# First keys and values summed block by block, two-tile evictions, and a reordered set of loads in a transformer block

## The diff under test

The key and value products of chunk 0 are summed as each modulation block comes (kv_block). Chunk 0's keys and first queries, and the context's keys, are evicted two tiles at a time (pair_main, pair_tail). Loads of the context, of x and of wq start after other blocks, and the m1f buffers change places. The norm product (hat) is always on VectorE. Scores get an earlier priority (ABIAS), and the scheduler counts VectorE as slower while GpSimd is busy (SHARE). The ring of gate weights has 6 buffers in place of 8. Of the 32 dots, 28 run before the end of the units (8 before), on up to 4 buffers. The loads of the residual (xacc) wait until w_out has landed. In the second norm the product is on VectorE, and the modulation on ScalarE or VectorE.

```diff
-ABIAS = 0
+ABIAS = 20
 TABPEN = 90
+SHARE = 1.6
...
-        def cost(g, e):
+        def cost(g, e, t):
             ops = self.groups[g]
             c = 1.28 if swap(g, e) else 0.0
             if ops[0].alts:
-                return c + ops[0].alts[e][1]
+                c += ops[0].alts[e][1]
+                return c * SHARE if e == "dve" and ops[0].sb and free["pool"] > t + 0.3 else c
+            if e == "dve" and ops[0].sb and free["pool"] > t + 0.3:
+                c += (SHARE - 1) * sum(o.cost for o in ops)
...
-    m1f = [T.tile((OQ, OQ + 8192, OQ + 16384, OQ + 24576, kb(189.75), kb(197.75), kb(165.75), kb(137.75))[i], [128, 8, 2, 128], F32, "m1f%d" % i)
+    m1f = [T.tile((OQ, kb(197.75), kb(189.75), OQ + 24576, OQ + 8192, OQ + 16384, kb(165.75), kb(137.75))[i], [128, 8, 2, 128], F32, "m1f%d" % i)
...
-    sqn = [T.tile(kb(103.75 + i), [128, 512], BF16, "sqn%d" % i) for i in range(8)]
+    sqn = T.tile(kb(103.75), [128, 8, 512], BF16, "sqn")
...
+    pscr = []
+    for i in range(2):
+        o = kb((137.75, 149.75)[i])
+        pscr.append(dict(sq=T.tile(o, [128, 2, 512], BF16, "psq%d" % i), vb=T.tile(o + 2048, [128, 2, 512], BF16, "pvb%d" % i),
+                         sroot=T.tile(o + 4096, [128, 2, 512], F32, "psr%d" % i),
+                         t=T.tile((o + 8192, kb(165.75))[i], [128, 2, 512], F32, "pta%d" % i)))
...
+            q = nrm["sq"][:, k:k + 2, :n]
+            T.op(None, None, reads=[(self.sk, "x")], writes=[(nrm["q"], k)], sb=True, alts={
+                "act": (lambda e: e.activation(out=q, in_=src[:, k:k + 2, :], func=AF.Square), 0.2 + n / 625),
+                "dve": (lambda e: e.tensor_tensor(out=q, in0=src[:, k:k + 2, :], in1=src[:, k:k + 2, :], op=ALU.mult), 0.12 + n / 475)})
...
-            tt_any(src[:, k, :], src[:, k, :], r[:, :n], ALU.mult, [(self.sk, "x"), rk], [(self.sk, "h", k)], 0.1 + n / 420, 0.12 + n / 950)
+            T.op("pool" if self.pool else "dve", lambda e: e.tensor_tensor(out=src[:, k, :], in0=src[:, k, :], in1=r[:, :n], op=ALU.mult),
+                 reads=[(self.sk, "x"), rk], writes=[(self.sk, "h", k)], cost=1.45 if self.pool else 0.12 + n / 950, sb=True)
...
+    def kv_block(j):
+        wk = [("wkv",), ("hT0", j)]
+        for jj in range(2):
+            T.op("pe", lambda e, jj=jj: e.matmul(ps[jj], lhsT=wkv[:, j, jj * 128:(jj + 1) * 128], rhs=hT[0][:, j, :], start=(j == 0), stop=(j == 7)),
+                 reads=wk, writes=[PS(jj)], inc=False, cost=0.22)
+        for t in range(4):
+            vb = (2, 7)[t // 2]
+            T.op("pe", lambda e, t=t, vb=vb: e.matmul(ps[vb][:, (t % 2) * 256:(t % 2 + 1) * 256], lhsT=hT[0][:, j, t * 128:(t + 1) * 128],
+                                                      rhs=wkv[:, j, 256:512], start=(j == 0 and t % 2 == 0), stop=(j == 7 and t % 2 == 1)),
+                 reads=wk, writes=[PS(vb)], inc=(t == 3), cost=0.115)
...
         n0.mod(fb)
-    dma("sp", xst["c"][:], ctxd.rearrange("p (k n) -> p k n", k=8), ("xstc", "x"), "xstc", after=[("modab", 2)])
-    load_x(4, "h", ("modab", 2))
-    load_x(1, "b", ("modab", 3))
-    dma("pool", wq[0][:], kview(wqd[0]), ("wq0",), "wq0", after=[("modab", 4)])
+        kv_block(fb)
+    dma("sp", xst["c"][:], ctxd.rearrange("p (k n) -> p k n", k=8), ("xstc", "x"), "xstc", after=[("modab", 3)])
+    load_x(4, "h", ("modab", 5))
+    load_x(1, "b", ("modab", 5))
+    dma("pool", wq[0][:], kview(wqd[0]), ("wq0",), "wq0", after=[("modab", 5)])
...
+    def pair_main(w, mms, n, gci, ci, dst, dkeys):
+        i = pp["i"] % 2
+        pp["i"] += 1
+        sc, b = pscr[i], mms()
+        src = psall[:, b * 512:b * 512 + 2 * n].rearrange("p (a n) -> p a n", a=2)
+        bk = [PS(b + x) for x in range(w)]
+        T.op("act", lambda e: e.activation(out=sc["sq"][:, :, :n], in_=src, func=AF.Square), reads=bk, writes=[("psq%d" % i,)],
+             cost=0.2 + n / 625)
+        g = gcol[:, gci:gci + 1]
+        if ci is not None:
+            rope = ropeT[ci]
+            for cs, nm in ((1, "vb"), (0, "t")):
+                T.op("dve", lambda e, cs=cs, nm=nm: e.scalar_tensor_tensor(
+                    out=sc[nm][:, :, :n], in0=src, scalar=g, in1=rope[:, cs:cs + 1, :].to_broadcast([128, 2, n]), op0=ALU.mult, op1=ALU.mult),
+                    reads=bk + [("fcon",)] + rope_keys(ci, cs), writes=[("p%s%d" % ("vb" if cs else "ta", i),)], cost=0.22 + n / 475)
+        else:
+            T.op("dve", lambda e: e.tensor_scalar(out=sc["t"][:, :, :n], in0=src, scalar1=g, scalar2=None, op0=ALU.mult),
+                 reads=bk + [("fcon",)], writes=[("pta%d" % i,)], cost=0.15 + n / 475)
+        pair_tail()
+        pp["pend"] = (w, i, n, ci is not None, dst, dkeys)
...
+    def pair_tail():
+        if pp["pend"] is None:
+            return
+        w, i, n, rp, dst, dkeys = pp["pend"]
+        pp["pend"] = None
+        sc = pscr[i]
+
+        def spread(lhs, nm, key, b):
+            for a in range(2):
+                T.op("pe", lambda e, a=a: e.matmul(psall[:, b * 512 + a * n:b * 512 + (a + 1) * n], lhsT=lhs, rhs=sc[nm][:, a, :n],
+                                                   start=True, stop=True),
+                     reads=[("cmt",), key], writes=[PS(b + x) for x in range(w)], inc=(a == 1), cost=n / 2330)
+            return psall[:, b * 512:b * 512 + 2 * n].rearrange("p (a n) -> p a n", a=2), [PS(b + x) for x in range(w)]
+
+        s2, sk = spread(bones, "sq", ("psq%d" % i,), 3)
+        r2, rk = spread(permm, "vb", ("pvb%d" % i,), 5) if rp else (None, None)
+        sr, tk = ("psr%d" % i,), ("pta%d" % i,)
+        T.op("act", lambda e: e.activation(out=sc["sroot"][:, :, :n], in_=s2, func=AF.Ln, scale=1.0 / 64, bias=EPS),
+             reads=sk, writes=[sr], tab="ln", cost=0.2 + n / 625)
+        T.op("act", lambda e: e.activation(out=sc["sroot"][:, :, :n], in_=sc["sroot"][:, :, :n], func=AF.Exp, scale=-0.5),
+             reads=[sr], writes=[sr], cost=0.22 + n / 625)
+        if rp:
+            T.op("dve", lambda e: e.tensor_tensor(out=sc["t"][:, :, :n], in0=r2, in1=sc["t"][:, :, :n], op=ALU.add),
+                 reads=rk + [tk], writes=[tk], cost=0.18 + n / 475)
+        tt_any(dst, sc["t"][:, :, :n], sc["sroot"][:, :, :n], ALU.mult, [tk, sr], dkeys, 0.1 + n / 210, 0.12 + n / 450, 2.0)
...
+    def q_pair(ci, ti, b):
+        if qT[ci] is None:
+            qT[ci] = T.tile(OQ + 8192 * ci, [128, 8, 512], BF16, "qT%d" % ci)
+
+        def mms():
+            for a in range(2):
+                for j in range(8):
+                    T.op("pe", lambda e, a=a, j=j: e.matmul(ps[b + a], lhsT=wq[ti // 4][:, j, (ti % 4 + a) * 128:(ti % 4 + a + 1) * 128],
+                                                            rhs=hT[ci][:, j, :], start=(j == 0), stop=(j == 7)),
+                         reads=[("wq%d" % (ti // 4),), ("hT%d" % ci, j)], writes=[PS(b + a)], inc=(j == 7))
+            return b
+
+        pair_main(2, mms, 512, 0, ci, qT[ci][:, ti:ti + 2, :], [("qT%d" % ci, ti + a, x) for a in range(2) for x in range(4)])
...
-    for u in kv4(0):
-        u()
+    k_pair(0, 0, True)
+    v_unit(0, 0, 2)
+    v_unit(0, 1, 7)
     norm_front(nctx)
+    q_pair(0, 0, 0)
     norm_back(nctx, range(8))
-    kc_unit(0)
+    kc_pair(2)
+    q_pair(0, 2, 0)
     vc_unit()
-    kc_unit(1)
-    for ti in range(4):
-        q_unit(0, ti)
-    qk_tail()
-    nrm.update(sq=[T.tile(kb(67.25 + i), [128, 512], BF16, "sqm%d" % i) for i in range(8)], q="sqm%d",
+    pair_tail()
+    scr = []
...
-        t = T.tile(kb(157.75 + 2 * ((r + 4) % 8)), [128, 8, 128], BF16, "rg%d" % r)
-        dma("pool", t[:].rearrange("p k n -> p (k n)"), c1wd[j, p], ("rg%d" % r,), "rg%d" % (r % 8))
+        t = T.tile(kb(157.75 + 2 * ((r + 4) % 6)), [128, 8, 128], BF16, "rg%d" % r)
+        dma("pool", t[:].rearrange("p k n -> p (k n)"), c1wd[j, p], ("rg%d" % r,), "rg%d" % (r % 6))
...
-    dots = []
+    dots_n = [0]
 
     def dot(i):
-        sg, sgk = stg[i % 2], ("stg%d" % (i % 2),)
-        dma("sp", sg[:], mod2d[i], sgk, "stg%d" % (i % 2))
+        u = dots_n[0] % len(stg)
+        dots_n[0] += 1
+        sg, sgk = stg[u], ("stg%d" % u,)
+        dma("sp", sg[:], mod2d[i], sgk, "stg%d" % u)
...
+            stg += [T.tile(kb(193.75 + 4 * i), [128, D], F32, "stg%d" % (i + 1)) for i in range(3)]
+        if ui == 16:
+            stg = [T.tile(kb(169.75), [128, D], F32, "stg0")]
...
+        if 16 <= ui < 24:
+            dot(2 * ui - 32)
+            dot(2 * ui - 31)
         if 24 <= ui < 32:
-            dot(ui - 24)
+            for d in range(16 + 3 * (ui - 24) // 2, 16 + 3 * (ui - 23) // 2):
+                dot(d)
...
-        dma("sp", xacc[cc][:], xTd[:, 4096 * cc:4096 * (cc + 1)].rearrange("p (k n) -> p k n", k=8), ("xacc%d" % cc, "x"), "xacc%d" % cc)
+        dma("sp", xacc[cc][:], xTd[:, 4096 * cc:4096 * (cc + 1)].rearrange("p (k n) -> p k n", k=8), ("xacc%d" % cc, "x"), "xacc%d" % cc,
+            after=[("wo",)])
...
-        for d in range(4 + 4 * i, 8 + 4 * i) if i < 7 else ():
```

(102 more changed lines are left out.)

30 lines of the change are left out of this document (10 added, 20 removed).

## What the kernel has to compute

```python
mod_x = jax.nn.silu(c) @ mod_w[l] + mod_b[l]          # (B, 6D): sh1, sc1, g1, sh2, sc2, g2
hc = modulate(rms_norm(ctx, norm1_g[l]), csh1, csc1)
kv_c = hc @ w_in[l][:, Q_W:REST_START]
kc = rms_norm(heads(kv_c[..., :KV_W], N_KV_HEADS), k_norm_g[l])
h = modulate(rms_norm(x, norm1_g[l]), sh1, sc1)
proj = h @ w_in[l]                                     # [q | k | v | pooling channels | gate logits]
q = apply_axial_rope(rms_norm(heads(proj[..., :Q_W], N_HEADS), q_norm_g[l]), cos, sin)
k = apply_axial_rope(rms_norm(heads(proj[..., Q_W:Q_W + KV_W], N_KV_HEADS), k_norm_g[l]), cos, sin)
attn = window_attention(q, k, v, kc, vc, sink[l])
mix = (ga * (attn @ w_attn_proj) + gp * p) @ w_out     # p: pooling branch; ga, gp: sigmoid gates
x_next = x + g1 * mix
x_next = swiglu_sublayer(x_next, sh2, sc2, g2, norm2_g[l], w_up[l], w_down[l])
```

## Where the time went without the edit

| What | us |
|---|---|
| Time, median of 3 runs (range) | 1108.11 (1107.03 to 1109.01) |
| Time of the profiled execution | 1107.89 |
| Its span (slowest of 8 cores) | 1106.3 |
| TensorE (PE) matmul busy | 998.2 (90%) |
| VectorE (DVE) busy | 570.1 (52%) |
| Longest wait of TensorE for w_out (L1067) | 10.3 |
| w_out, in the chain that ended last: start 526.09, length | 49.32 |
| First product with w_out (L1067) in that chain, start | 575.54 |

### One profiled run, no edit

The page is one execution under the profiler, slowest core; times in us unless marked ns, Lnnn a source line. Parts: engine busy times, 40 slices in busy tenths (PEclk is TensorE's granted clock), DMA queues, the critical chain, the costliest instruction groups (busy, mean ns, idle before and its releaser), DMA issues.

```text
span 1106.3 us, 15017 instructions; the slowest of 8 cores (1099.3 to 1106.3 us)
## 1 busy us (share of the span) xinstructions
PE 998.2 (90%) x6062; PEld 464.7 (42%) x6062; DVE 570.1 (52%) x996; ACT 449.4 (41%) x615; POOL 269.2 (24%) x272
## 2 busy tenths in 40 slices
PE   1276768899999999999969899999999999999998
PEld 0143334444444444444424344444444444444443
DVE  4358888854655666688317973223422225322244
ACT  2446776857888877765113351110011110011100
POOL 3025354455434445310213431000000000000000
PEclk9988889899999999999989999999999999999999
DMA  9994110164454646966993507222042220022034
GB/s 235 283 219 115 27 22 1 22 92 60 59 85 59 81 66 90 192 175 182 257 252 70 145 8 106 38 38 38 1 68 39 38 39 18 1 39 39 1 134 171
DMA packets 38598, 99.71 MB, mean 90 GB/s; under 512 B 2944, under 2 KB 7936, under 8 KB 36224
## 3 DMA queue, kind: packets, MB, share of 16 engines
q0 software_dynamic: 25760, 45.32, 28.1%
q1 hardware_dynamic: 12768, 53.42, 14.8%
HBM read 135.66 MB, written 8.39 MB: 130 GB/s over the span
## 4 chain that ended last, share of the span: by engine, by line
PE 72%; DMA 11%; DVE 10%; ACT 3%; issue 1%; POOL 1%; SPq 0%; DVEq 0%; POOLq 0%; ACTq 0%
PE psall L1128 25%; PE psall L1142 14%; PE psall L863 12%; PE psall L570 6%; DMA wo<-w_out 4%; PE psall L699 3%; PE psall L669 3%; DMA m1f<-mod 3%; PE psall L1067 2%; DVE h2T L1096 2%; PE psall L756 2%; DMA xsth<-xT 2%; PE psall L610 1%; DMA stg<-mod 1%; DVE stg L912 1%
## 5 line engine op out<-in xcount | busy, mean ns | idle before, releaser
L1128 PE MATMUL psall<-h2T,wu 128*128 128x512 bf16 x1408 | 305.0, 379 | 2.0 <-DVE actT L1132 1.4
L1128 PEld LDWEIGHTS psall<-h2T,wu 128*128 128x128 bf16 x1408 | 137.6, 98 | 168.5 <-DVE actT L1132 1.9
L1131 ACT ACTIVATE sil<-psall 128x512 f32<-128x512 f32 x88 | 52.5, 597 | 349.8 <-PE psall L1128 342.1
L1132 DVE TENSOR_TENSOR actT<-psall,sil 128x512 bf16<-128x512 f32 x88 | 60.7, 691 | 230.1 <-PE psall L1128 227.5
L672 ACT ACTIVATE pT<-psall 128x1024 bf16<-128x1024 f32 x160 | 160.2, 1024 | 30.2 <-PE psall L669 20.6
L1142 PE MATMUL psall<-actT,wd 128*128 128x512 bf16 x704 | 152.4, 379 | 0.0
L1145 DVE SCALAR_TENSOR_TENSOR xacc<-psall,dotc,xacc 128x512 f32<-128x512 f32 x96 | 72.1, 751 | 80.0 <-PE psall L1142 80.0
L1142 PEld LDWEIGHTS psall<-actT,wd 128*128 128x128 bf16 x704 | 68.9, 98 | 83.0
L359 POOL DMA_DIRECT2D wu<-w_up_p x22 | 15.8, 720 | 275.6 <-PE psall L1128 275.6
L863 PE MATMUL psall<-hT,rg 128*128 128x512 bf16 x320 | 75.8, 380 | 1.0 <-ACT csc L885 0.9
L570 PE MATMUL psall<-hT,wq 128*128 128x512 bf16 x256 | 60.9, 382 | 0.6 <-DVE ta L580 0.5
(11 more groups left out here) (169 smaller groups left out, 1348.8 us busy)
## 6 DMA issues: line engine op xcount, KB each, us to landing
stg<-mod SPq DMA_DIRECT2D x32, 512.0 KB, 4.4
rg<-w_c POOLq DMA_DIRECT2D x60, 256.0 KB, 4.6
wu<-w_up_p POOLq DMA_DIRECT2D x22, 512.0 KB, 5.4
m1f<-mod SPq DMA_DIRECT2D x8, 1024.0 KB, 29.9
xacc<-xT SPq DMA_DIRECT2D x4, 2048.0 KB, 16.8
out<-xacc SPq DMA_DIRECT2D x32, 256.0 KB, 2.2
cw<-w_c POOLq DMA_DIRECT2D x6, 768.0 KB, 16.8
xsta<-xT SPq DMA_DIRECT2D x2, 2048.0 KB, 16.0
```

Source lines behind the costliest of these rows:

```text
L1128: T.op("pe", lambda e, k=k, ab=ab: e.matmul(ps[bs + ab], lhsT=wu[us][:, ab, k, :], rhs=h2T[:, k, cc * 512:(cc + 1) * 512], start=(k == 0), ...
L1132: T.op("dve", lambda e: e.tensor_tensor(out=actT[:, fi, cc * 512:(cc + 1) * 512], in0=ps[bs + 1], in1=sil[si][:], op=ALU.mult), reads=[PS( ...
```

## On the chip

The edit hardly moved the run time (-0.34%).

The time fell from 1108.53 us (median of 6 runs, 1107.03 to 1110.28) to 1104.72 us (from 1102.54): a ratio of 0.9966, interval 0.9955 to 0.9977. That is faster by 3.8 us, where 22 us were forecast, and outside the range of 1072 to 1100. The profiled execution took 1103.03 us, its slowest core (core 2) 1101.4 us.

The account below looks back on a forecast made before the run. TensorE was taken as the limit between start and handover, busy over 99%, so gains come only at those two places: 10.3 + 2 + 10 = 22 us, giving 1086 us, 1072 to 1100 eight times in ten.

Parts of the forecast that it names:

- The wait for w_out: Handover to the output projection, 560 to 580 us: TensorE's one wait for w_out goes whole, returning 10.3 us.
- "About 2" us behind it: 600 to 630 us, VectorE full: fewer dots there and half the modulation on ScalarE return about 2 of 3.2 us lost.
- The start, 10 us: Up to about 220 us: chunk 0's value matmuls end near 47 to 50 us, not 64.29; 10 of 15 us counted.
- What VectorE gives back in the start: 80 to 220 us: norm products add about 16 x 0.6 us to VectorE, but GpSimd leaves the 1466 ns products: a wash.
- The step that cost most: Between start and handover, about 220 to 570 us: TensorE is busy over 99%, so rescheduling there should return nothing.
- The rival named in the forecast: Start: two-wide evictions hold bank pairs, score-first priorities starve the norms; start loses 16 us, 1112 us; slower given 0.04.

## Afterwards

### Why the prediction was wrong

The forecast was 1086 us, in a range of 1072 to 1100; the kernel took 1104.72, from 1108.53. The main cause: the gain that was expected from the handover came, and more, but much of it was given back in the attention units, which the forecast put at nothing, and the start brought 1 us in place of 10. For the median core the two profiled executions show 17.6 us gained from the handover on, 8.2 lost in units 16 to 32 and 1.2 gained up to the first gate product. The time goes by the slowest core, and from the slowest core before to the slowest after the same three are 20.2 gained, 16.4 lost and 2.0 gained.

- **The wait for w_out, forecast to go whole (10.3 us): right.** The load landed after 14.8 us (forecast 15 to 17) on the slowest core, and no core's TensorE waited for it; before, the wait was 10.3 us on the slowest core and 6.4 to 10.7 over all. From the 673rd of the 896 gate and branch products to the first product with w_out the median core took 49.8 us, and 58.0 before. With the moved dots put back behind the units, but the residual's loads still waiting for w_out, that stretch stayed at 50.0 us and w_out took about 20 us, where it had taken 49.3: by elimination the residual's loads made the wait. No run put them alone back.

- **"About 2" us behind it: too small.** The output projection went from 68.5 to 61.7 us, and what follows from 462.2 to 459.6. The forecast read only TensorE's idle 3.2 us of a 30 us window in which VectorE was full (29.74 us), and not the stretches on both sides of it. With the second norm put back alone the projection took 64.3 us, with the dots put back alone 63.2: both halves of the relief count, and they overlap.

- **The start, 10 us: the step that failed was that chunk 0's keys and values, taken block by block with the loads behind block 5, end at 47 to 50 us and pull the rest forward.** They ended at 56.5, and that was not what the rest waited for. The weights of the key and value products, w_kv, landed only at 42.6 us (at 46.6 before, where nothing waited for them); TensorE stood 16.9 us before the first key product, and the next modulation blocks stood behind it in its order. So block 5 was late, and with it the loads tied to it: the first load of the query weights wq went out at 52.1 us (median), 40.3 before. The first query product started at 80.0 us, 79.7 before. With the key and value products put behind all blocks, wq went out at 43.1, the first query product started at 73.1, and the kernel took 1099.75 us (0.9919 of the time before, against 0.9966 as changed), though the products themselves ended later.

- **What VectorE gives back in the start: right in its mechanism.** The forecast set 16 more norm products on VectorE against the GpSimd products beside which they cost more, and called it a wash. The means of two chunks fell from 1466 and 1212 ns to 808 and 688, and VectorE's work from 180 to 220 us from 35.01 to 32.26 us. The price stands in one stretch of the timeline of the kernel before, slowest core:

```profile
108.29 6.01 POOL L363 TENSOR_TENSOR xstb<-xstb,rm 128x512 f32<-128x512 f32 x4 [4.91 <-ACT rm L451]
108.36 3.42 DVE L363 TENSOR_TENSOR xstb<-xstb,rm 128x512 f32<-128x512 f32 x2
...
114.51 0.68 DVE L363 TENSOR_TENSOR xstb<-xstb,rm 128x512 f32<-128x512 f32 x1
```

The same product takes VectorE about 1.7 us while GpSimd does its own, and 0.68 alone. Over the whole kernel 18 such products of the four chunks cost the slowest core's VectorE 22.8 us before, and all 32 cost 23.0 after: a wash, as forecast. The 7 us by which moving the key and value products behind the blocks brought the first query product forward were 4.3 us at the first gate product.

- **The step that cost most: that TensorE is busy over 99% between the start and the handover, so that rescheduling there should return nothing.** The term of the sum was put at nothing; it was a loss. A stretch that has nothing to gain can still lose, and the change let dots into units 16 to 24 (17 of the 32 start there in the trace, none before) and took two buffers from the ring of gate weights. Units 16 to 24 went from 108.5 to 112.9 us in the median and to 118.3 on the slowest core. With the dots back where they were they took 108.4 again. The timeline of VectorE in the changed kernel, slowest core, shows how:

```profile
382.31 1.23 DVE L1029 SCALAR_TENSOR_TENSOR stg<-stg,crep 128x1024 f32<-128x1024 f32 x1 [2.28 <-DMA stg<-mod]
...
384.19 0.17 DVE L820 RECIPROCAL rdt<-rdt 128x4 f32<-128x4 f32 x1
...
384.98 0.41 DVE L821 TENSOR_TENSOR Otok<-psall,rdt 128x256 bf16<-128x256 f32 x1
385.88 0.42 DVE L830 COPY qT<-psall 128x512 bf16<-128x512 bf16 x1 [0.21 <-PE psall L828]
```

VectorE stood 2.28 us before a dot whose load had not landed, and the softmax's reciprocal and scaling, for which TensorE's transpose waits, stood behind the dot; TensorE stood 1.98 us before that transpose. On this core VectorE's waits for dot loads add up to 11.3 us, and TensorE's waits for the scaled results to 5.0 us up to the end of the units. A second buffer for the dots made these units longer (119.5 us), since the scheduler then placed them earlier by its estimate of 3.8 us for a load, 21 of them in this stretch; the kernel's time, 1105.44 us, is not clearly another. With that estimate raised by 6 us and nothing else changed, no dot waited on any core, the units took 111.8 us in the median and 112.6 at most, and the kernel 1099.80, although units 24 to 32 grew to 83.7. So of what the change lost in units 16 to 24 the waits for loads were 1.1 of 4.4 us in the median, and 6.5 of 9.8 on the slowest core.

Behind such waits the granted clock fell too. In the changed kernel, slowest core, the windows of 10 us from 325 to 515 us have it at 1.00 but for two, one behind this wait and one in and behind the wait for a gate weight (see below); before, it was 1.00 from 220 to 560 us. A row's third number from its end is the mean of the window, here 0.83 and 0.66, between the two levels 2.4 GHz (1.00) and 1.2 GHz (0.50):

```profile
385.00:395.00 10.00, 9.55 (x82) 4.57 (x83) 6.30 (x12) 6.40 (x9) 7.14 (x7) 0.83 0.82 155
...
465.00:475.00 10.00, 6.54 (x40) 2.46 (x40) 1.52 (x5) 2.52 (x3) 0.53 (x1) 0.66 1.09 184
```

The Trainium skill's page Perfetto Trace Analysis, in its section Tensor Engine Instruction (MATMUL, LD_WEIGHTS), says that ScalarE, VectorE and GpSimd run strictly first in, first out, and that TensorE reorders only so far that it can pull weight loads ahead. By that rule nothing can pass a dot or a key product that waits; the trace agrees, with the 2.28 us above and the 16.9 us before the first key product.

- **Units 24 to 32, not in the forecast:** 75.5 to 79.3 us in the median, 82.3 on the slowest core. There six loads of 768 KB share the queue with the ring of gate weights. From 430 to 500 us a ring load landed after a median of 22.5 us before and 26.0 after (slowest cores); eight buffers covered that, six did not, and TensorE waited 0.7 to 6.0 us on every core. With eight buffers again, and three dot buffers in place of four, no core waited, and the kernel took 1099.53 us. The dots are not the cause here: 16 start in these units before and 15 after, and with the dots back where they were and six ring buffers the units took 81.6 us.

- **The rival named in the forecast (two-wide evictions and priorities that lengthen the start, 1112 us) did not come:** the first gate product came 1.2 us earlier, not 16 later. The 3.3 us in units 16 to 24 that remain with the dots when nothing waits for their loads were not taken apart further; TensorE's waits in these units were 3.3 us then on most cores, and 0.4 before.

### What to carry to other kernels

Work that is moved off a full engine into a stretch that looks free takes its loads along. In an engine's fixed order an operation that waits for a load holds all behind it, so place it by the landing that the trace shows under that stretch's traffic, not by a quiet estimate, and look at what the next stretch pays (here 4.4 us in the median). Before forecasting that an earlier product pulls the start forward, list which loads its inputs need, when they land in the trace at hand, and which loads are tied to what stands behind it. In an eight-core kernel, look at the spread of the cores too: in the profiled executions the median core gained 9.4 us and the slowest 4.9, over all executions about 5.6 and 3.9.

### What the runs showed that was not expected

A second buffer for a load can stretch the units that it was meant to shorten: units 16 to 24 took 119.5 us in the median with two buffers, 112.9 with one, because the schedule follows the buffers and draws more dots in. Loads of the same 512 KB landed after 3.85 to 8.87 us in the chain of the kernel with two buffers. The Trainium skill's page DMA: Bandwidth & Descriptors gives, in its section Anatomy of one DMA, about 2.0 us plus the bytes at 436 GB/s for a load issued by GpSimd, from which 3.2 us is an estimate for this size; these loads are issued by SyncE, beside others, and the trace of the changed kernel has a median of 4.9 us: the measurement decides.

The eight cores run the same program on the same schedule, yet VectorE's waits for dot loads in units 16 to 24 went from 1.4 us on one core to 11.3 on another. Why some cores' loads land later was not tried.
